# Moving 40 of 96 adaptive-modulation slots to GpSimd and ScalarE, and the first block's slots out of the weight ring

## The chip, the core and the metric

The kernel runs on one core of a Trainium2 chip. The metric is device time in microseconds (us). One core has TensorE (PE, matrix products), VectorE (DVE), ScalarE (ACT), GpSimd (POOL) and SyncE (SP, which here only issues DMAs). Each engine works through its own instructions in order and waits on semaphores that others raise.

## What is computed

Two transformer-like blocks on 256 tokens of width 2048, all in float32. The first has latent attention and a gated recurrence side by side, then a layer that gathers 128 rows of two 16384-row tables for each token ("peer"). The second has two layers, each scaled and shifted by vectors made from a condition:

```
def ada_params(cond, w, b):
    mod = jax.nn.silu(cond) @ w + b
    return jnp.split(mod, 3, axis=-1)
...
        sh_l, sc_l, g_l = ada_params(c, ada_w[layer], ada_b[layer])
        sh_c, sc_c, g_c = ada_params(c_ctx, ada_w[layer], ada_b[layer])
        xm_l = x_lat * (1.0 + sc_l) + sh_l
        xm_c = x_ctx * (1.0 + sc_c) + sh_c
```

`ada_w` is 2 x 2048 x 6144, that is 96 tiles of 128 x 2048 words (1 MB each). The change is only about these 96 matrix-vector tiles, called ada slots below.

## The kernel before

**Stages.** The head (0 to about 490 us) does the first block up to the peer layer: gemms in_q, in_kv, in_x, uq, ukv, gates, in_y, then attention, w_out, and the four chunks of pq. The row stage (to about 1858 us) gathers 512 peer rows of 1 MB, issued by POOL as indirect DMAs. The latent stage follows: chunks l_q, l_k, l_g, l_v, l_u, l_o, l_zp, l_z with the mLSTM between them, w_even (4 chunks), a layer norm, odd (12 chunks), w_odd (4 chunks).

**The ring.** All weights and all ada slots pass in one order through four places of 1 MB (`ring`, `RING = 4`). SP issues load n when load n-4 is released. A gemm slot is released by its last matmul; in the latent stage a slot is released by the instruction that makes the low part of its second piece; an ada slot by its dot product. `ADA_AT` says how many ada slots follow each gemm slot.

**Ada slots before.** DVE multiplies a slot by a broadcast row of the condition and sums it in one instruction (`ada_dots`, L1556, 128 x 2048). 32 slots of the first layer are dual: two rows (`COND1[0]`, `COND1[1]`), so two instructions. The 48 slots of layer 0 are done in the head: 8 before c_raw (the evacuated in_q and in_kv), 8 around in_x, 8 before the q/k work (`ukv`), 18 in w_out, 6 at pq. Of layer 1, 20 are done in l_q to l_v, 12 in w_even, 16 in odd.

**The split gemms** of the latent stage multiply in three passes with a high and a low part. A ring slot is two pieces. ACT copies a piece to its high part (`split_hi`, L1075), DVE (L1570) or, for l_u, l_o, l_zp and l_z, POOL (L599) subtracts it from the piece to get the low part, and PE (L699) uses both. There are four places for pieces. At the start of a group (x2T, yT, x3T) the transposed activations are split in the same way: ACT and POOL do the even units (L584), DVE the odd ones (L1529 from PSUM, L1537, L1538). From l_q 1 to l_v 0 DVE also runs four convolution units a chunk (L1910 to L1912, from PSUM).

**The head's order on DVE** (in order, one engine): ada dots, four norms of CQ and CKR (small L1490 to L1497), ada dots with the in_x copies (L1631) between, CQT and CKVT (L1638, L1646), on which PE's uq waits, 32 conv instructions (L1653, L1655), 8 ada dots, the q/k work (L1689 to L1704, `qk_ready`), the recurrence (L1709 to L1716, `scan_done`), and then the copies of the transposed rotary parts (L1721, L1722), on which the scores wait. POOL has three multiplications there: L549 (needed at L1713), L553 and L555.

Of the kernel before, what the change touches and what calls it, by code (L numbers as in the profile page):

```python
# [24 lines left out]
ALU = mybir.AluOpType  # L25
# [3 lines left out]
P = 128  # L29
D = 2048  # L30
S = 256
TT = S // P
# [15 lines left out]
RING = 4  # L48
# [17 lines left out]
def row_slot(n):  # L66
# [6 lines left out]
ADA_SEQ = [(0, _k, True) for _k in range(16)] + [(0, _k, False) for _k in range(32, 40)]  # L73
ADA_SEQ += [(0, _k, True) for _k in range(16, 20)] + [(0, 40, False)] + [(0, _k, True) for _k in range(20, 29)]
ADA_SEQ += [(0, 41, False)] + [(0, _k, True) for _k in range(29, 32)] + [(0, _k, False) for _k in range(42, 48)]
ADA_SEQ += [(1, _k, False) for _k in range(48)]

ADA_AT = {("in_q", 0): (1, 1, 1, 1), ("in_kv", 0): (1, 1, 1, 1), ("in_x", 0): (1, 1, 1, 1), ("in_x", 1): (1, 1, 1, 1),
          ("ukv", 3): (8,),
          ("w_out", 0): (1, 1, 1, 2), ("w_out", 1): (1, 1, 2, 1), ("w_out", 2): (1, 1, 1, 2), ("w_out", 3): (1, 1, 1, 0),  # L80
          (("pq", 0), 0): (2, 2, 1, 1)}
# [10 lines left out]
def ada_dots_until(n):  # L92

    return sum(2 if dual else 1 for _, _, dual in ADA_SEQ[:n])

# [36 lines left out]
class Plan:  # L132


    def __init__(self):
        self.unit, self.slot, self.release, self.loads = {}, {}, [], []
        self.used = self.piece_used = self.ada = 0
# [12 lines left out]
    def gemm_chunk(self, name, c, slots, units, width):  # L150
# [3 lines left out]
        for s in range(slots):  # L154
# [7 lines left out]
            self.ada_slots(ADA_AT.get((name, c), NO_ADA)[s])  # L162
# [5 lines left out]
    def ada_slots(self, count):  # L168

        for _ in range(count):  # L170
            n = self.ada
            self.ada += 1
            self.slot["ada", n] = len(self.loads)
            self.loads.append(("ada", n, 0, 2048))
            self.release.append((("ada_dot", ada_dots_until(n + 1)),))

    def split_chunk(self, name, c, units):
# [3 lines left out]
        for j in range(8):  # L181
# [4 lines left out]
            if j % 2:  # L186
# [3 lines left out]
                self.ada_slots(ADA_AT.get((name, c), NO_ADA)[j // 2])  # L190
# [18 lines left out]
def make_plan():  # L209
# [62 lines left out]
    assert p.ada == len(ADA_SEQ)  # L272
# [3 lines left out]
def build(nc, t, out):  # L276
    plan = make_plan()
    ctx = ExitStack()
    with ctx:
# [196 lines left out]
        ADA0_DOTS, ADA1_DOTS, GATE1_DOTS = ada_dots_until(48), ada_dots_until(80), ada_dots_until(96)  # L476


# [40 lines left out]
        def _(sp):  # L519
            sp.dma_start(x3[:, 0, :], t["x"][0:P, :]).then_inc(sem("x_loaded0"), 16)  # L520
            for n, (name, c, s, width) in enumerate(plan.loads):
# [3 lines left out]
                if name == "ada":  # L525
                    l, k, _ = ADA_SEQ[c]
# [16 lines left out]
        def _(pool):  # L543

            nc.gpsimd.memset(XR[:, :, 0:3], 0.0).then_inc(sem("padded"), 1)

            pool.wait_ge(sem("gates_done"), 1)
# [7 lines left out]
            nc.gpsimd.tensor_tensor(GA, II, II, ALU.mult).then_inc(sem("rec_sq"), 1)  # L555

# [44 lines left out]

            for name, c in LAT:
                if name != "l_g":
                    split_lo(name, c)
            whole_lo("yT", HI_Y, LO_Y, WHOLE_Y, range(0, 8, 2))
            for c in range(4):
                split_lo("w_even", c)
# [1735 lines left out]
```

## Time and profile before

| | us |
|---|---|
| median of 3 runs | 2818.37 (2816.67 to 2820.94) |
| the profiled execution | 2811.51 |
| its span on the core | 2809.7 |
| PE busy | 1957.0 (70%) |
| DVE busy | 1991.1 (71%) |
| ACT busy | 561.3 (20%) |
| POOL busy | 1019.0 (36%) |
| granted TensorE clock, mean | 0.882 |

The busy shares are means over three stages with different limits, so no engine "is" the bound; each stage has to be read by itself. Times of lines are from the span's start.

### The profile page before, as it was taken

The numbers are of one execution on the slowest core, as the hardware profiler recorded it, in microseconds if no ns is written. First come the engines' busy times: TensorE is split into PE (matmuls) and PEld (weight loads), VectorE is DVE, ScalarE is ACT, GpSimd is POOL, SyncE is SP. The second block draws the span as 40 slices with busy tenths as digits, with TensorE's granted clock in tenths as the row PEclk, the third lists the DMA queues.
The fourth block names the chain that finished last, engine by engine and source line by source line (L and its number), as shares of the span: only waits on it lengthen the run. The fifth ranks groups of instructions, "written<-read, shape, count | busy, mean of one in ns | idle before, by whom it ended". The sixth has DMA issues, their size and how long they took to land.

```text
span 2809.7 us, 20509 instructions
## 1 busy us (share of the span) xinstructions
PE 1957.0 (70%) x7600; PEld 1339.8 (48%) x7600; DVE 1991.1 (71%) x2461; ACT 561.3 (20%) x804; POOL 1019.0 (36%) x600
## 2 busy tenths in 40 slices
PE   6989898969201777777776000039899898799987
PEld 3748446855000222222222000039788777688865
DVE  6866775887898666444445999988664878666566
ACT  2043200010000000010000000023434343445432
POOL 0001000353587565554554888820066540000000
PEclk9989999989655999999999555569999999899998
DMA  7763585999999999999999999967744467587632
GB/s 278 283 234 120 214 320 201 385 400 421 422 409 422 421 421 422 422 422 421 421 422 422 422 422 422 422 268 282 276 148 145 140 253 286 217 293 287 213 137 103
DMA packets 123507, 887.56 MB, mean 316 GB/s; under 512 B 13840, under 2 KB 14352, under 8 KB 16528
## 3 DMA queue, kind: packets, MB, share of 16 engines
q0 software_dynamic: 73728, 536.90, 46.0%
q1 hardware_dynamic: 45792, 325.87, 31.3%
q10 hardware_dynamic: 3888, 23.49, 2.1%
q8 instruction: 60, 0.98, 0.1%
q14 instruction: 39, 0.32, 0.0%
HBM read 884.11 MB, written 2.10 MB: 315 GB/s over the span
## 4 chain that ended last, share of the span: by engine, by line
PE 41%; DMA 27%; POOL 14%; DVE 12%; issue 4%; ACT 1%; SPq 0%; DVEq 0%; ACTq 0%
PE psum L699 23%; DMA W<-in_peer_v,W 15%; POOL W L573 9%; PE psum L665 7%; POOL early_rows L573 6%; PE psum L641 4%; DMA early_rows<-in_peer_v,W 3%; PE psum L871 3%; DMA early_rows<-in_peer_u,W 3%; DMA W<-in_peer_u,W 3%; DMA ring<-in_ada 1%; PE psum L916 1%; DMA ring<-in_w_out 1%; DVE ring L1556 1%; DVE split L1570 1%
## 5 line engine op out<-in xcount | busy, mean ns | idle before, releaser
L699 PE MATMUL psum<-split,hi 128*128 128x512 f32 x1664 | 522.0, 395 | 27.0 <-DVE split L1570 19.7
L1895 DVE CUSTOM_DVE_ANT_0 W<-W,XN 128x2048 f32<-128x2048 f32 x150 | 340.7, 2291 | 215.3 <-DMA W<-in_peer_u,W 214.5
L871 PE MATMUL psum<-W,HT 128*128 128x512 f32 x624 | 287.4, 604 | 281.1 <-ACT HT L1275 182.3
L1075 ACT ACTIVATE split<-ring 128x1024 fp32r<-128x1024 f32 x272 | 283.1, 1057 | 426.1 <-PE psum L699 331.0
L699 PEld LDWEIGHTS psum<-split,hi 128*128 128x128 f32 x1664 | 317.0, 191 | 94.8 <-issue 24.3
L1570 DVE TENSOR_TENSOR split<-ring,split 128x1024 fp32r<-128x1024 f32 x208 | 250.6, 1223 | 151.7 <-ACT split L1075 150.9
L573 POOL DMA_INDIRECT W<-in_peer_u,W x150 | 217.6, 1450 | 367.4 <-DVEq L1877 235.0
L1895 DVE CUSTOM_DVE_ANT_0 early_rows<-early_rows,XN 128x2048 f32<-128x2048 f32 x106 | 241.0, 2291 | 137.5 <-DMA early_rows<-in_peer_u,W 136.3
L573 POOL DMA_INDIRECT W<-in_peer_v,W x154 | 277.3, 1801 | 165.0 <-PE psum L871 136.2
L871 PEld LDWEIGHTS psum<-W,HT 128*128 128x128 f32 x624 | 112.9, 190 | 455.6 <-issue 309.2
L665 PE MATMUL psum<-HT,ring 128*128 128x256 f32 x1280 | 289.4, 390 | 42.3 <-ACT HT L1239 22.3
L665 PEld LDWEIGHTS psum<-HT,ring 128*128 128x128 f32 x1280 | 250.5, 196 | 80.1 <-ACT HT L1239 22.5
L740 PE MATMUL psum<-cst,X 128*128 128x128 f32 x64 | 11.9, 374 | 339.9 <-DVEq L1973 323.7
L599 POOL TENSOR_TENSOR split<-ring,split 128x1024 fp32r<-128x1024 f32 x64 | 158.6, 2500 | 243.8 <-ACT split L1075 243.8
L871 PE MATMUL psum<-early_rows,HT 128*128 128x512 f32 x400 | 185.3, 606 | 66.0 <-DMA early_rows<-in_peer_v,W 66.0
L573 POOL DMA_INDIRECT early_rows<-in_peer_v,W x102 | 185.9, 1822 | 115.9 <-PE psum L871 92.2
L699 PE MATMUL psum<-split,lo_odd 128*128 128x512 f32 x512 | 200.5, 392 | 0.0
L1969 DVE SCALAR_TENSOR_TENSOR X<-W,X 128x2048 f32<-128x2048 f32 x76 | 178.7, 2352 | 10.6 <-DMA W<-in_peer_v,W 1.4
L573 POOL DMA_INDIRECT early_rows<-in_peer_u,W x106 | 142.8, 1347 | 99.4 <-DVE W L1895 71.4
L740 PEld LDWEIGHTS psum<-cst,X 128*128 128x128 f32 x64 | 11.5, 203 | 341.2 <-DVEq L1973 324.6
L1275 ACT ACTIVATE HT<-cst,W 128x128 f32<-128x128 f32 x128 | 51.0, 401 | 565.8 <-PE psum L871 565.8
L871 PEld LDWEIGHTS psum<-early_rows,HT 128*128 128x128 f32 x400 | 72.4, 191 | 178.6 <-ACT HT L1275 102.9
(317 smaller groups left out, 2806.8 us busy)
## 6 DMA issues: line engine op xcount, KB each, us to landing
ring<-in_ada SPq DMA_DIRECT2D x96, 1024.0 KB
ring<-in_odd SPq DMA_DIRECT2D x48, 1024.0 KB
ring<-in_w_out SPq DMA_DIRECT2D x16, 1024.0 KB
ring<-in_pq SPq DMA_DIRECT2D x16, 1024.0 KB
ring<-in_c_k SPq DMA_DIRECT2D x16, 1024.0 KB
ring<-in_c_v SPq DMA_DIRECT2D x16, 1024.0 KB
ring<-in_w_even SPq DMA_DIRECT2D x16, 1024.0 KB
ring<-in_w_odd SPq DMA_DIRECT2D x16, 1024.0 KB
```

The lines of the kernel that those rows point to most:

```text
L573: nc.gpsimd.indirect_dma_start(row, None, t["peer_" + table], bass.IndirectOffsetOnAxis(ap=EIDX[:, c:c + 1], axis=0),).then_inc(full, 16)
L599: nc.gpsimd.tensor_tensor(split[:, to + 1024:to + 2048], ring[:, at:at + 1024], split[:, to:to + 1024], ALU.subtract).then_inc(sem("lo_poo ...
L641: m = nc.tensor.matmul(o[tt][:, 0:width], lhs[:, k, tt * P:(tt + 1) * P], sl[:, kk * width:(kk + 1) * width], start=(k == 0), stop=(k == s ...
L665: m = nc.tensor.matmul(o[a][:, S * b:S * b + S], sl[:, kk * 512 + m4 * P:kk * 512 + m4 * P + P], rhs[:, k, :], start=(k == 0 and b == 0), ...
L699: m = nc.tensor.matmul(dst, lhs, rhs, start=(k == 0 and b == 0 and not (features and i % 2)), stop=(k == KD - 1 and b == 2 and not (featur ...
L871: m = nc.tensor.matmul(o[c], DIAG[j % DIAGS], row[:, 512 * c:512 * c + 512], start=(j == 0), stop=(j == P - 1))
L916: m = nc.tensor.matmul(o[:, 0:MD + 1], DEC[d][:, kt, tt * P:(tt + 1) * P], v, start=(n == 0), stop=(n == len(tiles) - 1))
L1075: A(split[:, 2048 * (n % PIECES):2048 * (n % PIECES) + 1024], ring[:, at:at + 1024], ACT.Copy)\
L1275: A(DIAG[j % DIAGS], IDENT, ACT.Copy, scale=PACT[:, j:j + 1]).then_inc(sem("diag_ready"), 1)
L1570: TT_(split[:, to + 1024:to + 2048], ring[:, at:at + 1024], split[:, to:to + 1024], ALU.subtract)\
L1895: V.tensor_tensor_reduce(out=row, in0=row, in1=xn3[:, tt, :], scale=1.0, scalar=0.0, op0=ALU.mult, op1=ALU.add, accum_out=PACT[:, c:c + 1])\
L1969: STT(x3[:, 1, :], row, PACT[:, P + j:P + j + 1], x3[:, 1, :], ALU.mult, ALU.add)\
```

## The change

The 96 slots are two lists. `ADA_DVE` (56 slots) stays with DVE. `ADA_POOL` (40 slots: 8 dual ones of the first layer, 32 single ones of the second) is multiplied on POOL with `tensor_tensor` (L585 of the changed kernel) and summed on ACT with an `activation` Copy that accumulates (L1191). As these sums lack the bias, POOL adds it afterwards (L593).

The 48 slots of the first layer leave the ring. 40 go to DVE through two places in turn, 8 to POOL through two places and a third for the product. POOL issues all these loads (L502), and load n for DVE waits until dot n-2 is done. The ring carries only weights in the head; in the latent stage it carries the same order of slots as before.

```diff
+ADA_POOL = [(0, _k, True) for _k in range(24, 32)] + [(1, _k, False) for _k in range(32)]
+FIRST_DVE, FIRST_POOL = 40, 8
+
+ADA_FIRST = {"in": 6, "in_x0": 3, "in_x1": 3, "ukv": 8, "w_out0": 4, "w_out1": 4, "w_out2": 4, "w_out3": 2, "pq": 6}
...
+        ADA_PLACE = {"dve": [EARLY_ROWS[:, 4096:6144], XN[:, 0:2048]], "pool": [X[:, 0:2048], XN[:, 2048:4096]]}
+        ADA_PRODUCT = X[:, 2048:4096]
...
+            def ada_loads(first, last):
+
+                for n in range(first, last):
+                    if n >= 2:
+                        pool.wait_ge(sem("ada_dot"), ada_dots_until(n - 1))
+                    if n == 21:
+                        wait_unit(pool, ("score", 2 * NH - 1))
+                    ada_load(pool, "dve", n)
...
+            ada_load(pool, "dve", 0)
+            pool.wait_ge(sem("xn_ready"), TT)
+            ada_load(pool, "pool", 0)
+            wait_unit(pool, ("xT", 7))
+            ada_load(pool, "dve", 1)
+            pool.wait_ge(sem("cond_ready"), 2)
+            for n in range(FIRST_POOL):
+                if n + 1 < FIRST_POOL:
+                    if n:
+                        pool.wait_ge(sem("ada_sum"), ada_sums_until(n))
+                    ada_load(pool, "pool", n + 1)
+                if n:
+                    pool.wait_ge(sem("ada_sum"), ada_sums_until(n) - 1)
+                ada_product(ADA_PRODUCT, n, 0, COND1[0])
+                ada_loads(min(2 * n + 2, 14), min(2 * n + 3, 14))
+                ada_product(ada_place("pool", n)[0], n, 1, COND1[1])
+                ada_loads(min(2 * n + 3, 14), min(2 * n + 4, 14))
+            pool.wait_ge(sem("ada_bias"), 2)
+            ada_biases(0, 24, 32, 2)
+            ada_loads(14, 21)
             pool.wait_ge(sem("gates_done"), 1)
...
+            ada_loads(21, FIRST_DVE)
...
             for name, c in LAT:
+                ada_products(sum(ADA_AT.get((name, c), NO_ADA)))
                 if name != "l_g":
                     split_lo(name, c)
             whole_lo("yT", HI_Y, LO_Y, WHOLE_Y, range(0, 8, 2))
+            pool.wait_ge(sem("cond_ready"), 4)
             for c in range(4):
+                ada_products(sum(ADA_AT["w_even", c]))
                 split_lo("w_even", c)
...
+            ada_sums(2)
             for name, n, dst, s0 in (("in_q", QL, CQ, 4), ("in_kv", KVL, CKR, 6)):
...
+                ada_sums(1 if name == "in_q" else 5)
```

On POOL in the head, the changed kernel first; X, XN and early_rows are the places outside the ring, and the products read early_rows, where the two condition rows lie:

```order
L570 MEMSET W 128x8x3
L502 DMA early_rows<-in_ada 128x2048
L502 DMA X<-in_ada 128x2048
L502 DMA XN<-in_ada 128x2048 x2
L585 ISA
L585 TENSOR_TENSOR X<-X,early_rows 128x2048
L502 DMA early_rows<-in_ada 128x2048
L585 TENSOR_TENSOR X<-X,early_rows 128x2048
L502 DMA XN<-in_ada 128x2048
L502 DMA X<-in_ada 128x2048
L585 TENSOR_TENSOR X<-XN,early_rows 128x2048
```

and the same place before:

```order
L545 MEMSET W 128x8x3
L549 ISA
L549 TENSOR_TENSOR W<-W 128x2048
L553 TENSOR_TENSOR W<-W 128x2048
L555 TENSOR_TENSOR W<-W 128x2048
```

Products and loads alternate, and the old L549 now stands behind 16 products and 21 loads for DVE.

On ACT in the head, before the evacuations of in_q (128x512) and in_kv, in the changed kernel:

```order
L1180 ACTIVATE early_rows<-early_rows 128x2048 x2
L1191 ACTIVATE X,ada<-X 128x2048 x3
L1191 ACTIVATE XN,ada<-XN 128x2048
L1199 ACTIVATE W,stat<-psum 128x512
L1201 ACTIVATE W<-psum 128x512
L1199 ACTIVATE W,stat<-psum 128x512
L1201 ACTIVATE W<-psum 128x512
L1191 ACTIVATE X,ada<-X 128x2048 x2
L1199 ACTIVATE W,stat<-psum 128x256
```

Four sums come ahead of in_q's evacuation and two ahead of in_kv's; before there were none.

On POOL between the split of x2T and the pieces of l_u (the changed kernel; before, the second line was not there):

```order
L653 TENSOR_TENSOR lo_even<-W,hi 128x512 x4
L585 TENSOR_TENSOR ring<-ring,XN 128x2048 x20
L668 TENSOR_TENSOR split<-ring,split 128x1024 x64
L653 TENSOR_TENSOR lo_y<-W,hi_y 128x512 x4
L585 TENSOR_TENSOR ring<-ring,XN 128x2048 x12
```

20 products now follow the split of x2T and 12 the split of yT. On DVE the dots between the pieces are gone.

## Rows read from the trace of the kernel before

**Rows 1.** Stretches: us; busy PE, PEld, DVE, ACT, POOL; clock, DMA share, GB/s.

```profile
146.00:268.00 122.00, 108.43 (x432) 79.27 (x432) 85.68 (x151) 42.60 (x73) 13.04 (x3) 0.93 0.53 191
...
440.00:590.00 150.00, 121.19 (x575) 105.32 (x574) 113.49 (x288) 17.57 (x33) 35.98 (x26) 0.92 0.83 328
...
590.00:1858.00 1268.00, 599.44 (x1472) 265.50 (x1472) 907.53 (x874) 65.81 (x146) 787.55 (x487) 0.80 1.01 419
...
2289.00:2379.00 90.00, 89.29 (x383) 71.94 (x384) 76.09 (x75) 32.09 (x33) 0.00 (x0) 1.00 0.87 327
```

**Rows 2.** PE's waits in the head: for what, us in total, times, longest.

```profile
PE psum L665 <- DMA ring<-in_in_x: 5.7, 2, 3.6
...
PE psum L665 <- DMA ring<-in_in_y: 10.5, 1, 10.5
...
PE psum L641 <- DMA ring<-in_w_out: 4.1, 4, 2.0
...
PE psum L665 <- DMA ring<-in_pq: 3.8, 1, 3.8
```

**Rows 3.** Timeline of POOL and DVE: start, us, line, operation, [idle before].

```profile
192.17 4.91 POOL L549 TENSOR_TENSOR W<-W 128x2048 f32<-128x2048 f32 x1 [191.30 <-ACTq L1127]
...
192.84 6.38 DVE L1556 CUSTOM_DVE_ANT_0 ring<-ring,early_rows,col 128x2048 f32<-128x2048 f32 x1
...
259.46 4.53 POOL L553 TENSOR_TENSOR W<-W 128x2048 f32<-128x2048 f32 x1 [62.38 <-ACTq L1148]
...
264.06 3.60 POOL L555 TENSOR_TENSOR W<-W 128x2048 f32<-128x2048 f32 x1
```

**Rows 4.** Timeline: POOL's low parts at 2195 and small DVE operations beside them.

```profile
2195.03 21.00 POOL L599 TENSOR_TENSOR split<-ring,split 128x1024 fp32r<-128x1024 f32 x8 [17.95 <-ACT split L1075]
...
2209.02 2.33 DVE L1492 TENSOR_SCALAR stat<-stat 128x4 int32<-128x4 int32 x1
...
2216.08 0.16 DVE L1496 TENSOR_TENSOR stat<-stat 128x4 f32<-128x4 f32 x1
```

**Rows 5.** Timeline of DVE in the head.

```profile
35.96 2.35 DVE L1556 CUSTOM_DVE_ANT_0 early_rows<-ring,early_rows,col 128x2048 f32<-128x2048 f32 x1 [0.30 <-DVE W L1612]
...
203.69 1.75 DVE L1689 TENSOR_TENSOR W<-W 128x1536 f32<-128x1536 f32 x1
...
259.56 0.42 DVE L1721 COPY XN<-psum 64x256 f32<-64x256 f32 x1 [9.66 <-PE psum L785]
```

**Rows 6.** DVE's waits from 35 to 204 us.

```profile
DVE ring L1556 <- DMA ring<-in_ada: 18.9, 4, 15.7
...
DVE early_rows L1556 <- DMA ring<-in_ada: 16.5, 12, 3.0
```

**Rows 7.** Timeline: POOL issues the first peer row, DVE starts on it.

```profile
490.90 1.12 POOL L573 DMA_INDIRECT W<-in_peer_u,W  x1 [223.23 <-DVEq L1877]
...
498.95 2.29 DVE L1895 CUSTOM_DVE_ANT_0 W<-W,XN 128x2048 f32<-128x2048 f32 x1 [8.40 <-DMA W<-in_peer_u,W]
```

**Rows 8.** DMA issues: queue, count, KB each, median us to landing.

```profile
W<-in_ln_g ACTq DMA_DIRECT2D x2, 1024.0 KB, 4.3
```

**Rows 9.** Chain of waits at the start: start, us, what.

```profile
1.18 10.80 DMA col<-in_cols
```

**Rows 10.** Timeline of ACT: one accumulating pass over 128x2048.

```profile
13.88 1.89 ACT L1093 ACTIVATE W<-X 128x2048 f32<-128x2048 f32 x1
```

**Rows 11.** Timeline (POOL, PE) and chain where the two split groups start.

```profile
1868.97 1.27 POOL L584 TENSOR_TENSOR lo_even<-W,hi 128x512 fp32r<-128x512 f32 x1 [0.51 <-ACT hi L1057]
...
1874.75 68.13 PE psum L699 x552
...
2289.71 0.70 PE L699 MATMUL psum<-split,hi_y 128*128 128x512 f32 x2 [2.04 <-DVE split L1570]
```

**Rows 12.** Groups by form, 1898 to 1967 us: count, busy us, mean ns.

```profile
L1570 DVE TENSOR_TENSOR split<-ring,split 128x1024 fp32r<-128x1024 f32 x22 | 25.9, 1220 | 3.1 <-ACT split L1075 3.0
...
L1912 DVE SCALAR_TENSOR_TENSOR W<-psum,col,W 128x255 f32<-128x255 f32 x12 | 5.8, 483 | 0.4
```

More of the change, by code:

```diff
@@ L92, in ada_dots_until, with ada_sums_until @@
 def ada_dots_until(n):
-    return sum(2 if dual else 1 for _, _, dual in ADA_SEQ[:n])
+    return sum(2 if dual else 1 for _, _, dual in ADA_DVE[:n])
+def ada_sums_until(n):
+    return sum(2 if dual else 1 for _, _, dual in ADA_POOL[:n])
 LAT = (("l_q", 0), ("l_q", 1), ("l_k", 0), ("l_k", 1), ("l_g", 0), ("l_v", 0), ("l_v", 1), ("l_u", 0), ("l_u", 1),
@@ L161, in gemm_chunk, with ada_slots @@
                 self.release.append((self.full(self.unit[name, (c + 1) * units - 1]),))
[L162 removed]
+            if name == "l_g":
+                self.ada_slots("pool", ADA_AT["l_g", 0][s])
     def full(self, u):
         return f"bank_full{u % BANKS}", u // BANKS + 1
[L168 removed]
+    def ada_slots(self, eng, count):
         for _ in range(count):
[L171 to L175, printed above, removed]
+            n = self.ada[eng]
+            self.ada[eng] += 1
+            self.slot["ada_" + eng, n] = len(self.loads)
+            self.loads.append(("ada_" + eng, n, 0, 2048))
+            self.release.append((("ada_dot", ada_dots_until(n + 1)) if eng == "dve" else ("ada_sum", ada_sums_until(n + 1)),))
     def split_chunk(self, name, c, units):
@@ L1097, in _, with ada_sums @@
                 A(COND1[n], COND1[n], ACT.Silu).then_inc(sem("cond_ready"), 1)
+            ada_next = [0]
+            def ada_sums(count):
+                for n in range(ada_next[0], ada_next[0] + count):
+                    l, k, dual = ADA_POOL[n]
+                    for i in range(1 + dual):
+                        act.wait_ge(sem("ada_product"), ada_sums_until(n) + i + 1)
+                        place = ADA_PRODUCT if dual and not i else ada_place("pool", n)[0]
+                        A(place, place, ACT.Copy, accum_out=ada_v[:, l, k, i:i + 1]).then_inc(sem("ada_sum"), 1)
+                ada_next[0] += count
+            ada_sums(2)
             for name, n, dst, s0 in (("in_q", QL, CQ, 4), ("in_kv", KVL, CKR, 6)):
@@ L1547, in ada_dots @@
                     ada_done[0] += 1
-                    l, k, dual = ADA_SEQ[n]
-                    at = plan.slot["ada", n]
-                    dve.wait_ge(sem(f"slot_full{at % RING}"), 16 * (at // RING + 1))
-                    w_ = ring[:, 2048 * (at % RING):2048 * (at % RING) + 2048]
-                    rows = COND1 if n < 48 else [COND_LAT[(n >= 68) + (n >= 80)]]
+                    l, k, dual = ADA_DVE[n]
+                    w_, full, value = ada_place("dve", n)
+                    dve.wait_ge(full, value)
+                    rows = COND1 if n < FIRST_DVE else [COND_LAT[2]]
                     if dual and n:
@@ L1787, in _ @@
                 if i % 2 == 0:
-                    ada_dots(sum(ADA_AT["w_out", i // 2]))
+                    ada_dots(ADA_FIRST[f"w_out{i // 2}"])
                 wait_unit(dve, ("w_out", i))
```

100 lines of the change are left out of this document (70 added, 30 removed).

## The prediction, made before the changed kernel ran

> **What bounds the kernel now.** Read the busy time by stretch first [rows 1]. From 590 to 1858 us DMA is at a share of 1.01 and moves 419 GB/s: the row stage is bound by the transfer of rows, its bytes do not change, and whatever shifts its start shifts its end. From 2289 to 2379 PE is busy 89.29 of 90 us: w_even is bound by PE, and the dots there cost nothing as long as the low parts come in time. In the head PE is busy 108.43 of 122 and 121.19 of 150 us, so the head is PE with gaps. Then read what ends these gaps [rows 2]: in_x waits 5.7 us for its slots, in_y 10.5, w_out 4.1, pq 3.8. These are weights that stand in the ring behind ada slots. That is all that freeing the ring can give back at most, 24.1 us. DVE had slack as well: it waited 18.9 + 16.5 us for ada slots [rows 6] and 9.66 us for PE before it copied the rotary parts [rows 5].
>
> The third reading decides. POOL's L549 begins at 192.17; a dot that takes 2.35 us alone [rows 5] begins at 192.84 and takes 6.38 [rows 3]. So the dot stood still for 4.0 us, until POOL was done. At 2195 POOL does eight low parts in 21.0 us, and DVE's operations on 4 words take 2.33 us each, against 0.16 once POOL has stopped [rows 4]. In both places the two engines take turns, one instruction each, and the one that waits does nothing. The Trainium skill (SBUF — State Buffer, section on the two separate sides) speaks against the change in the same way: whichever of GpSimd and a DVE operation with two SBUF inputs starts first has the shared pair of ports for its whole instruction, and the other is blocked. The trace agrees with it in these rows.
>
> **The price of a product.** A 128x2048 product of two different tensors on POOL takes 4.53 us with DVE nearly idle, L553; L549's 4.91 contains a wait [rows 3]. I take 4.5 us; below it lies 3.6, L555, which reads only one tensor, above it 4.9 [rows 3]. A product reads two, as L553 does. The dot that it replaces took 2.35. So a slot that leaves DVE frees it for 2.35 us and can hold it up for 4.5. It holds up nothing only while DVE is idle or reads PSUM: I take the latter from the conv units, which I cost as running beside a product.
>
> **Head, on DVE.** Before, 35.96 to 203.69 is 167.7 us [rows 5]: 40 dots (94.0), waits for slots 35.4 [rows 6], the standstill 4.0, and so 34.3 of other work. Afterwards there are 32 dots in this part (12 dual slots, 8 single): 75.2. There are 16 products, 72.0 us, of which 2.5 run beside copies from PSUM, so 69.5 held up. They really meet: POOL's loads for DVE are queued between the products and wait for dots, and the products' next loads wait for ACT's sums, so the two engines advance in step, two slots of DVE to two products. ACT sums for 1.9 us a time [rows 10] and evacuates in_kv only after six sums; c_raw comes some 3 us after the sixth slot instead of before it. Last, the eight single slots before the q/k work go through two places: a dot done, 1.1 us to issue [rows 7], the landing, the next dot. For the landing I take 5 us, between 4.3 for a lone transfer of 1 MB [rows 8] and 8.05 from issue to use of the first gathered row [rows 7]. A pair of slots takes 8.4 us instead of 4.7, three times: 11 us of waits. Sum 34.3 + 75.2 + 69.5 + 3 + 11 = 193.0, DVE reaches the q/k work 25.3 us later. L549, now behind all this on POOL, stands in the q/k work and holds it up 4.5. Against this stand the 9.66 us of slack. Scores start 25.3 + 4.5 - 9.7 = **+20 us** late. PE is no longer the limit there: uq would start some 18 us late, since CQT comes late, while in_y's wait of 10.5 is gone, so PE is ready before DVE.
>
> A price that only a page gives: by the Trainium skill (DMA: Bandwidth & Descriptors, anatomy of one DMA from GpSimd), 2.0 us plus bytes over 436 GB/s makes 4.4 us for such a load, and by it the waits would be 9 us and the head +18; no row here shows a plain load issued by POOL.
>
> **Head, after attention.** w_out and pq have no ada slots in their ring now, and DVE has 26 dots (61 us) to fit into the 118 us of w_out: their waits of 4.1 and 3.8 go, nothing is late next. **-8**. POOL must have issued its last load before it can issue rows; its wait is for a dot that is done before the first top-k, so nothing. **Start:** POOL's first load is a third queue beside X and the columns, on which the first ACT instruction waits 10.80 us [rows 9]; 1 MB more at 422 GB/s is at most 2.5 us, **+1**. The row stage starts 13 us late.
>
> **Start of l_q.** POOL ends its part of x2T at 1870.2, and the ring's two ada slots landed long ago. So it multiplies at once, twice, 9.0 us, while DVE has a cast, two subtractions and the first two low parts to do, each now one turn behind. 1.1 us of this is beside a PSUM read. PE, which starts at 1874.75 [rows 11], starts **+8** late.
>
> **l_q to l_v.** A chunk of l_q takes PE 192 x 68.13/552 = 23.7 us [rows 11]. DVE needs 8 x 1.22 for low parts and 4 x 1.45 for conv units [rows 12], and with three products of which 1.5 us each run beside conv units 15.6 + 9.0 = 24.6. That is 1 us too much in three or four chunks. Behind l_g, where PE already waited for a load, a release now takes 4.5 + 1.9 instead of 2.35, about 4 us later. Ends: 0, if the four places for pieces absorb all of it, and 15, if DVE meets every product fully. I take **+6**. The dots that left DVE give back nothing, since PE waited for loads there, not for dots.
>
> **w_even.** The same at yT: PE starts at 2289.71 [rows 11], two products stand before the first low part, **+9**. Then ports: 8 x 1.22, two two-input updates of X (0.7 each) and 13.5 of products make 24.7 us a chunk, against 90/4 = 22.5 of PE: 2.2 a chunk, three of four times, less what the places absorb, **+5** (ends 0 and 10).
>
> odd, w_odd and the norms are untouched; the bias additions are small.
>
> **Sum.** 20 - 8 + 1 + 8 + 6 + 9 + 5 = +41. Against the profiled execution's own 2811.5 that is 2852.5. The median before is 6.9 above that execution, so the forecast is 2859.4, say 2859 us.
>
> **Rivals.**
> The ports are not what holds DVE up, and the change is *faster*. Then 69.5 and 3 vanish from the DVE sum, DVE is 47 us early instead of late, PE is the limit, and its waits of 24.1 us go, with some 3 in the latent stage: 2791 us. For it speaks that both engines take turns only in few places of this trace; against it that they do so wherever they meet, [rows 3] and [rows 4]. The point from which it decides: with 16 products, a standstill of under 69.5 - 20 = 49.5 us, 3.1 us a product, leaves attention on time.
>
> The holds are real but slack swallows much of them. A product costs 3.6 us: 14 us less in the head, and 7 less at the two starts and in the chunks; and the four piece places absorb the 11 us of excess within chunks. That is +9, 2827 us. For it speaks that ACT runs ahead by four pieces (11 us of PE); against it 4.53 in the one clean row.
>
> POOL is slower still. Products of 4.9 us (+7 in the head, +8 behind) and landings of 8.05 us (+9): 2883 us. For it speaks that the peer rows' issues and dots disturb each other; against it that in the head DMA is far from full.
>
> **Chances.** Forecast 0.60, slack 0.17, faster 0.15, slower still 0.08. The forecast's own range is 2840 to 2880 from the ends given above. The range that should hold 8 times in 10 takes in the slack case and most of the slow one: 2808 to 2890, and leaves out the faster one. 0.2% is 5.6 us, about what a measurement of this kernel tells from no change. Faster by more: 0.14; within it: 0.04; slower by more: 0.82.
>
> **What would show each step.** Dots in the head of 6.8 us where a product runs, and 2.3 where none does; sixteen products between 38 and about 180 us; in_kv evacuated at about 91 instead of 77; PE's uq at about 165 instead of 147; no wait of in_y for DMA; DVE at the q/k work at about 229; scores at about 288 instead of 268; no waits for DMA in w_out and pq; the first peer row at about 503; PE's first latent product 8 us further behind x2T's transposes than now, the same in w_even; chunks of w_even of 24 us. It is wrong if dots keep 2.35 us beside products, or if a chunk of w_even stays at 22.3 us.

## The result, and the profile after

The changed kernel takes 2867.52 us (median of 4 runs, 2861.73 to 2869.65) against 2819.36 for the kernel before (4 runs, 2816.67 to 2820.94): 1.0169 of it, with a 95% interval of 1.0151 to 1.0186. It is slower by 48 us; the prediction was 2859, with a range of 2808 to 2890. The profiled executions are 2861.73 (span 2859.9) and 2811.51 (span 2809.7), 50.2 us apart, and these two traces are compared here.

The span falls apart at marks that both timelines have: DVE's first dot, its first q/k instruction, the first copy of a transposed rotary part, the first matmul of w_out and the first transpose of fT, the first and the last peer row that POOL issues, and the first matmuls of the split groups. What lies between two marks, in us:

| stretch | before | after | difference | predicted |
|---|---|---|---|---|
| start to first dot | 35.96 | 38.27 | +2.3 | +1 |
| first dot to q/k work | 167.73 | 191.18 | +23.5 | +25.3 |
| q/k work to rotary copies | 55.87 | 46.34 | -9.5 | -9.7 + 4.5 |
| attention, to w_out | 47.47 | 46.94 | -0.5 | 0 |
| w_out | 123.88 | 118.85 | -5.0 | -4.1 |
| to the first peer row | 59.99 | 53.70 | -6.3 | -3.8 |
| peer rows | 1345.86 | 1345.71 | -0.1 | 0 |
| last row to l_q | 37.99 | 45.36 | +7.4 | +8 |
| l_q to the end of l_z | 404.62 | 422.76 | +18.1 | +6 |
| to w_even | 10.34 | 18.84 | +8.5 | +9 |
| w_even | 89.85 | 102.51 | +12.7 | +5 |
| the rest, to DVE's last instruction | 426.76 | 426.12 | -0.6 | 0 |
| all | 2806.32 | 2856.58 | +50.3 | +41 |

The stretches as the profile groups them (columns as in [rows 1], where their partners stand; w_even has moved to 2328):

```profile
146.00:268.00 122.00, 101.61 (x392) 73.20 (x392) 100.62 (x139) 44.84 (x68) 35.49 (x18) 0.91 0.57 209
440.00:590.00 150.00, 126.53 (x608) 110.85 (x608) 117.56 (x300) 16.26 (x32) 36.28 (x28) 0.92 0.77 304
590.00:1858.00 1268.00, 599.21 (x1472) 265.01 (x1472) 907.98 (x877) 70.20 (x155) 798.70 (x489) 0.80 1.01 420
2328.00:2430.00 102.00, 95.22 (x383) 75.04 (x384) 78.44 (x50) 52.12 (x54) 51.26 (x11) 0.95 0.77 286
```

The row stage is what it was, bound by the transfer of rows. In w_even PE, busy 89.29 of 90 us before, now has 7 us of gaps and a granted clock of 0.95 instead of 1.00.

PE's waits from 30 to 600 us, of the kernel after (for what, us in total, times, longest), answer to [rows 2]:

```profile
PE psum L724 <- DVEq L1765: 28.2, 1, 28.2
...
PE psum L868 <- DVE XN L1836: 4.5, 1, 4.5
```

No wait for DMA is left: all 24.1 us of [rows 2] are gone, as the change wants. In their place PE waits 28.2 us once, for DVE, before uq.

What DVE does there is read from the timeline of DVE and POOL after (start, us, line, operation), which answers to [rows 3]:

```profile
83.56 5.73 POOL L585 TENSOR_TENSOR X<-X,early_rows 128x2048 f32<-128x2048 f32 x1
84.86 6.59 DVE L1669 CUSTOM_DVE_ANT_0 XN<-XN,early_rows,col 128x2048 f32<-128x2048 f32 x1
...
92.86 4.53 POOL L585 TENSOR_TENSOR X<-XN,early_rows 128x2048 f32<-128x2048 f32 x1
...
93.86 0.16 DVE L1607 TENSOR_SCALAR stat<-stat 128x1 f32<-128x1 f32 x1
94.06 3.37 DVE L1609 TENSOR_TENSOR stat<-stat 128x1 f32<-128x1 f32 x1
...
159.76 8.98 POOL L585 TENSOR_TENSOR X<-X,early_rows 128x2048 f32<-128x2048 f32 x2
...
163.18 14.67 DVE L1767 TENSOR_SCALAR W<-W,col 128x256 f32<-128x256 f32 x1 [0.15 <-DVE W L1760]
...
168.70 4.53 POOL L585 TENSOR_TENSOR X<-XN,early_rows 128x2048 f32<-128x2048 f32 x1
...
173.19 4.50 POOL L585 TENSOR_TENSOR XN<-XN,early_rows 128x2048 f32<-128x2048 f32 x1
```

A dot beside a product takes 6.59 us, alone 2.35. At 92.86 a product runs undisturbed for 4.53 us: a DVE instruction with one input passes it in 0.16 us, the next one, with two inputs of one word each, stands until the product ends. At 163.18 a conv instruction of 0.41 us takes 14.67, behind the products: it stood until four of them, one already running, were through. The same instruction stands for 14.66 to 14.68 us in all five traces with this head.

The timeline at the start of l_q, of the kernel after (DVE, POOL, and PE's first matmul; in brackets the wait ahead of it), answers to [rows 11]:

```profile
1874.47 9.59 POOL L585 TENSOR_TENSOR ring<-ring,XN 128x2048 f32<-128x2048 f32 x2
1874.82 4.88 DVE L1652 TENSOR_TENSOR lo_even<-W,hi 128x512 fp32r<-128x512 f32 x1
...
1880.77 3.58 DVE L1651 CAST hi<-W 128x512 fp32r<-128x512 f32 x1
...
1884.99 3.49 DVE L1683 TENSOR_TENSOR split<-ring,split 128x1024 fp32r<-128x1024 f32 x3
...
1886.35 0.55 PE L782 MATMUL psum<-hi,split 128*128 128x256 f32 x1 [15.04 <-DVE split L1683]
```

A subtraction of 0.69 us and a cast of 0.43 each stand until the product beside them ends, and PE starts 7.4 us later after the last row than before.

Last the middle of w_even, where 12.7 us are lost (timelines of POOL, DVE, PE, SP's queue and ACT, kernel after):

```profile
2396.30 4.64 POOL L585 TENSOR_TENSOR ring<-ring,XN 128x2048 f32<-128x2048 f32 x1 [3.40 <-DMA ring<-in_ada]
...
2397.20 0.69 DVE L2283 TENSOR_TENSOR W<-psum,W 128x512 f32<-128x512 f32 x1
2397.92 3.57 DVE L2286 SCALAR_TENSOR_TENSOR X<-X,W 128x512 f32<-128x512 f32 x1
...
2402.25 9.02 DVE L1683 TENSOR_TENSOR split<-ring,split 128x1024 fp32r<-128x1024 f32 x4
...
2402.28 5.63 POOL L585 TENSOR_TENSOR ring<-ring,XN 128x2048 f32<-128x2048 f32 x1 [1.35 <-DMA ring<-in_ada]
...
2409.05 0.73 PE L782 MATMUL psum<-split,hi_y 128*128 128x512 f32 x2 [2.39 <-DVE split L1683]
...
2409.07 0.33 SPq L558 DMA_DIRECT2D ring<-in_w_even  x1
...
2413.93 1.06 ACT L1158 ACTIVATE split<-ring 128x1024 fp32r<-128x1024 f32 x1 [8.27 <-DMA ring<-in_w_even]
```

Read it from the top. The product at 2396.30 lets the instruction pass that reads PSUM (L2283, 0.69 us) and holds the update of X between two SBUF tensors (3.57 instead of 0.69). The next product lands on four low parts, 9.02 us instead of 4.9. PE runs dry for 2.39 us; and since a weight slot is released by these low parts, SP issues the next load only at 2409.07, and ACT has its piece at 2413.93. Two stretches of 5 us after that gap show what else it cost (columns as above):

```profile
2408.00:2413.00 5.00, 3.95 (x11) 3.13 (x12) 3.27 (x3) 0.00 (x0) 0.00 (x0) 0.69 0.58 203
2413.00:2418.00 5.00, 5.00 (x22) 4.00 (x22) 2.36 (x2) 3.91 (x4) 1.55 (x1) 0.97 0.99 418
```

The granted clock stands at the lower of its levels (1.2 in place of 2.4 GHz) for part of the first stretch, after PE has started again, and PE does 11 matmuls in it; in the second it does 22.

### The profile page after: what moved, and what is told of

Read it like the earlier page. It is cut to its first block, busy times and chain, and to the rows that moved or that the text cites. A ratio compares the mean times of both kernels' runs of the same rounds, so it can differ in the third digit from the quotient of the medians.

```text
span 2859.9 us, 20562 instructions
## 1 busy us (share of the span) xinstructions
PE 1962.1 (69%) x7600; PEld 1345.0 (47%) x7600; DVE 2037.1 (71%) x2365; ACT 652.9 (23%) x900; POOL 1292.7 (45%) x698
## 4 chain that ended last, share of the span: by engine, by line
PE 34%; DMA 24%; DVE 21%; POOL 15%; issue 6%; ACT 2%; DVEq 0%; ACTq 0%; SPq 0%; POOLq 0%
PE psum L782 20%; DMA W<-in_peer_v,W 13%; POOL W L642 9%; POOL early_rows L642 6%; PE psum L748 4%; PE psum L724 4%; DVE split L1683 4%; DMA early_rows<-in_peer_u,W 4%; DMA early_rows<-in_peer_v,W 3%; PE psum L954 2%; DMA W<-in_peer_u,W 2%; DVE early_rows L1669 1%; PE psum L999 1%; DMA XN<-in_ada 1%; DVE W L1767 1%
## 5 line engine op out<-in xcount | busy, mean ns | idle before, releaser
L1683 DVE TENSOR_TENSOR split<-ring,split 128x1024 fp32r<-128x1024 f32 x208 | 325.3, 1587 | 195.2 <-ACT split L1158 193.7
L748 PE MATMUL psum<-HT,ring 128*128 128x256 f32 x1280 | 279.1, 381 | 22.3 <-ACT HT L1338 22.3
L748 PEld LDWEIGHTS psum<-HT,ring 128*128 128x128 f32 x1280 | 244.1, 191 | 55.9 <-ACT HT L1338 22.5
L585 POOL TENSOR_TENSOR ring<-ring,XN 128x2048 f32<-128x2048 f32 x32 | 156.9, 4907 | 129.4 <-DMA ring<-in_ada 129.4
L642 POOL DMA_INDIRECT early_rows<-in_peer_u,W x106 | 149.2, 1408 | 97.5 <-DVE W L2009 69.2
L2083 DVE SCALAR_TENSOR_TENSOR X<-W,X 128x2048 f32<-128x2048 f32 x76 | 178.7, 2352 | 10.6 <-DMA W<-in_peer_v,W 1.4
```

The costliest lines, as they stand in the source:

```text
L585: nc.gpsimd.tensor_tensor(out, place, row, ALU.mult).then_inc(sem("ada_product"), 1)
L642: nc.gpsimd.indirect_dma_start(row, None, t["peer_" + table], bass.IndirectOffsetOnAxis(ap=EIDX[:, c:c + 1], axis=0),).then_inc(full, 16)
L748: m = nc.tensor.matmul(o[a][:, S * b:S * b + S], sl[:, kk * 512 + m4 * P:kk * 512 + m4 * P + P], rhs[:, k, :], start=(k == 0 and b == 0), ...
L1683: TT_(split[:, to + 1024:to + 2048], ring[:, at:at + 1024], split[:, to:to + 1024], ALU.subtract)\
L2083: STT(x3[:, 1, :], row, PACT[:, P + j:P + j + 1], x3[:, 1, :], ALU.mult, ALU.add)\
```

## The experiments

Nine variants ran, A and B twice each. A takes the head's products back, B those of the second block, C both; D, E and F shorten the products; G and H move them; I is a better version of C. In the diffs only the lines that make the difference are shown. D, E, F and H ran once, and so did A and B the first time.

**A. The first block back on DVE**, in two places outside the ring; the second block as in the change:

```diff
-ADA_POOL = [(0, _k, True) for _k in range(24, 32)] + [(1, _k, False) for _k in range(32)]
-FIRST_DVE, FIRST_POOL = 40, 8
+ADA_POOL = [(1, _k, False) for _k in range(32)]
+FIRST_DVE, FIRST_POOL = 48, 0
```

> The eight slots of the first block go back to DVE; all 48 of that block stay outside the ring, in two places that GpSimd loads. The second block is multiplied on GpSimd as in the change. Theory (a product on GpSimd makes DVE's two-input instructions wait for its whole length): in the head the 69.5 us held up and ACT's sums are gone, 16 dots (38 us) come back, and with two places a slot whose two dots take 4.7 us is loaded again in 0.6 + 5 to 7 us, so DVE waits some 1 us per dual slot and 2 per single one. DVE is at the q/k work at 200 to 210 us (229 in the change, 204 before), in_x and in_y don't wait for slots, w_out and pq give back 11 us as in the change: first peer row at 478 to 488 us (495 in the change), and the time is 2842 to 2852, since the second block still costs 46 to 47. Rival (what costs in the head is the loading through two places, not the products): q/k work stays at 225 or later, with waits of DVE for the places of 40 us and more, and the time stays at 2858 or above.

> The first block back on DVE in two places outside the ring, the second block on GpSimd as in the change: the earlier single look (2860.1), now timed. By the stages of that look the head gives 7.5 us and the second block costs 56, 23 of it within w_even where the change's own profile shows 12.7 with the same code. If the price of w_even differs from run to run (how loads, products and low parts meet), the times spread by 5 us or more; median 2850 to 2862, 1.012 to 1.016 of before.

Measured: 2860.14 the first time, which missed the expected 2842 to 2852 and lies in the rival's range; timed 2849.05 (4 runs, 2844.4 to 2850.9), 1.0118 of before (1.0094 to 1.0141), just under the second expectation. The rival's mechanism is out all the same: the q/k work starts at 205.1 and 200.8, as the theory had it, and the first peer row comes at 483.4 and 472.9, the second earlier than expected. It is the second block that did not follow: w_even took 112.8 and 108.8 us, with the code that takes 102.5 in the change. Its price differs from execution to execution; what decides it was not found.

**B. The second block back on DVE**, the head as in the change, first run once and then timed:

```diff
-ADA_DVE += [(1, _k, False) for _k in range(32, 48)]
-ADA_POOL = [(0, _k, True) for _k in range(24, 32)] + [(1, _k, False) for _k in range(32)]
+ADA_DVE += [(1, _k, False) for _k in range(48)]
+ADA_POOL = [(0, _k, True) for _k in range(24, 32)]
```

> The 32 slots of the second block go back to DVE, in the ring as before; the head is that of the change. Theory: all four costs behind the row stage (start of l_q 7, l_q to l_v 18, start of w_even 9, w_even 13 us) hang on the products, so from the last peer row to the end it takes what it took before (969.6 us within 2), and the time is 2811.5 + 4.4 = 2814 to 2818. l_q starts 38 us after the last peer row instead of 45, w_even takes 90 us instead of 102.5 and its granted clock stays at 1.00. Rival (the head leaves something behind, such as another phase of the ring or the load order, that slows the later groups): 2825 or more.

> The second block back on DVE, the head as in the change: the same kernel as the earlier single look (2826.0), now timed. Its head was 10 us slower than in the change's profile with the same code, all of it between the rotary copies and w_out, where the granted clock was 0.65 in place of 0.86. If that was the clock's chance state of one execution, the times spread over some 10 us and the median lies between 2815 and 2826, 0.999 to 1.003 of before: the part of the change in the head is worth about nothing by itself. Otherwise (the slower clock belongs to this code) all runs are at 2824 to 2828.

Measured: 2826.01 the first time, above the expected 2814 to 2818 and at the rival's number; timed 2825.41 (10 runs, 2817.05 to 2832.81), 1.0026 of before (1.0012 to 1.0040). The rival, that the head slows the later groups, is out: from the last row to the end the two profiles take 969.1 and 969.9 us, before took 969.6; w_even is 89.84 in both. So everything lost behind the row stage belongs to the products there. The head was dearer than in the change's own profile: the first peer row came 16.1 and 14.1 us after before's, not 4.4. Most of that is attention, 55.6 and 53.0 us against 46.9. One stretch of 18 us in it and the 24 us ahead, in the first run of B and then in the change (columns as above):

```profile
262.40:286.40 24.00, 12.50 (x67) 10.09 (x67) 18.99 (x30) 13.15 (x21) 8.11 (x2) 0.70 0.09 39
286.40:304.40 18.00, 17.89 (x52) 11.61 (x53) 6.26 (x26) 6.91 (x25) 0.00 (x0) 0.50 0.00 0
```

```profile
260.80:284.80 24.00, 12.38 (x75) 10.18 (x73) 18.94 (x30) 13.15 (x21) 8.11 (x2) 0.79 0.13 45
284.80:302.80 18.00, 16.02 (x85) 10.66 (x85) 10.44 (x46) 10.63 (x40) 0.00 (x0) 1.00 0.00 0
```

The same code, and in one the clock stands at the lower level for all 18 us, so that PE gets through 52 matmuls instead of 85. In the 24 us ahead of them PE is busy for half of the time in both traces, and the clock is already 0.70 in one and 0.79 in the other. The times of B spread over 16 us, and the median lies at the upper end of what was expected.

**C. Both back on DVE**: only the places outside the ring are left of the change, no product on POOL.

```diff
-ADA_POOL = [(0, _k, True) for _k in range(24, 32)] + [(1, _k, False) for _k in range(32)]
+ADA_POOL = []
...
-FIRST_DVE, FIRST_POOL = 40, 8
+FIRST_DVE, FIRST_POOL = 48, 0
```

> All 96 slots are dotted on DVE as before; only the 48 of the first block are taken out of the ring into two places that GpSimd loads. No product on GpSimd. If the two gains and costs add up, it is the sum of the other two runs: row stage 5 to 15 us earlier than before, nothing changed behind it, 2797 to 2808 in the profiled run, 0.995 to 0.999 of before: the part of the change that pays. Rival (DVE waits for two places as long as PE waited for the ring): 2808 to 2818, no difference.

Measured: 2804.9 us (9 runs, 2796.51 to 2813.85), 0.9955 of before (0.9937 to 0.9973). This is the part of the change that pays, 13 us. C also shows its limit. DVE's waits from 30 to 195 us in C, and the same from 298 to 432 beside w_out:

```profile
DVE early_rows L1628 <- DMA early_rows<-in_ada: 18.0, 7, 4.7
DVE early_rows L1628 <- DMA XN<-in_ada: 10.1, 5, 4.0
DVE XN L1628 <- DMA XN<-in_ada: 3.2, 3, 2.6
```

```profile
DVE early_rows L1628 <- DMA early_rows<-in_ada: 16.0, 8, 4.6
DVE early_rows L1628 <- DMA XN<-in_ada: 15.3, 7, 3.4
```

That is 31 us each time, and w_out takes 133 us instead of 124 (A's two traces, with the same head, have 25 and 20 us of such waits beside w_out, which takes 127 and 122). The DMA issues in the profile of the change (queue, count, KB each, median us to landing; C's own has 6.7) say why:

```profile
early_rows<-in_ada POOLq DMA_DIRECT2D x23, 1024.0 KB, 7.0
```

The two dots of the other place, 4.7 us, don't cover a landing of 7.

**D. Products of 128 columns.** All 48 products stay where they are, with their loads, waits and ACT's full sums, but 15/16 of each is left out, so that the results are not those of the kernel (ACT's sum is also scaled by 0.01, not shown):

```diff
-                nc.gpsimd.tensor_tensor(out, place, row, ALU.mult)
+                nc.gpsimd.tensor_tensor(out[:, 0:128], place[:, 0:128], row[:, 0:128], ALU.mult)
```

> The changed kernel, but each of GpSimd's 48 products multiplies 128 of its 2048 columns (the other 15/16 of these products are left out, and ACT's sum is scaled by 0.01); loads, waits, order and ACT's 48 full sums stay. Theory: nothing holds DVE up any more. Head: DVE has 75 us of dots and 34 of other work, PE is the limit there, first peer row at 470 to 480 us (495 in the change, 491 before); start of l_q, w_even and the groups within 3 us each of before; time 2785 to 2800. Rival one (ACT's sums and the ring slots that are held until them): the groups of the second block stay 20 us or more longer than before, w_even over 97 us, time 2820 or more. Rival two (only the head is held up by ports): head as the theory, second block as rival one, about 2830.

Measured: 2786.93 us. The q/k work starts at 194.56 and the first peer row is issued at 465.78, 9 and 25 us before the kernel before. l_q starts 38.17 us after the last row (before 37.99), l_q to the end of l_z takes 404.58 (404.62), w_even 91.37 (89.85). PE's only wait for DVE up to the q/k work, in that run:

```profile
PE psum L724 <- DVEq L1765: 2.9, 1, 2.9
```

28.2 us have become 2.9. ACT's sums, the longer hold of ring slots, the loads by POOL and the order of everything are as in the change, and behind the last row they cost 2 us together, where the full products cost 46. So nearly all of the loss hangs on how long a product lasts. Both rivals fall. In the head the hold itself can be read: the 32 dots ahead of the q/k work are busy for 124.0 us in the change and 80.3 in D (75.2 at 2.35 each), while DVE's waits for loads are 15.5 and 32.4. The dots of the change, from 38.2 to 229.45 us (columns: line, engine, operation, count, busy us, mean ns, idle before):

```profile
L1669 DVE CUSTOM_DVE_ANT_0 early_rows<-early_rows,col 128x2048 f32<-128x2048 f32 x16 | 58.7, 3693 | 8.4 <-DMA early_rows<-in_ada 7.8 <-DVE W L1726 0.3 <-DVE W L1737 0.3
L1669 DVE CUSTOM_DVE_ANT_0 XN<-XN,early_rows,col 128x2048 f32<-128x2048 f32 x10 | 47.4, 4741 | 7.7 <-DMA XN<-in_ada 7.7
L1669 DVE CUSTOM_DVE_ANT_0 early_rows<-XN,early_rows,col 128x2048 f32<-128x2048 f32 x6 | 17.9, 2992 | 0.0
```

In the groups D shortens two things at once: how long a product holds DVE up, and how much longer an ada slot stays in the ring. No run separates them there.

**E and F. Products of 1024 and 1536 columns.** The same edit with these widths; E leaves out half of each product and F a quarter:

```diff
-                nc.gpsimd.tensor_tensor(out, place, row, ALU.mult)
+                nc.gpsimd.tensor_tensor(out[:, 0:1024], place[:, 0:1024], row[:, 0:1024], ALU.mult)
```

> As the run with 128 columns, but each of GpSimd's 48 products multiplies 1024 of 2048 columns (the other half of these products is left out, ACT's sum scaled by 0.01), so a product takes some 2.3 us. The prediction put the point from which products delay attention at 3.1 us each. Theory (cost only where the hold passes a slack): the head is as with 128 columns, q/k work at 195 to 200 us and first peer row within 8 us of that run's 466; two products ahead of the first low parts cost 4 to 5 us at l_q and again at w_even; within the groups under 5 us, since a chunk of w_even needs 18 us of DVE and PE 22.5. Time 2793 to 2808. Rival (each us of product costs the same wherever it stands): the mean of 2787 and 2862, 2824.

> As the runs with 128 and 1024 columns, now 1536 of 2048 (a quarter of the products is left out), so a product holds DVE some 3.4 us. It tells whether the stage time within the groups follows the mean load of DVE or what meets at one place. A chunk of w_even needs 9.8 us of low parts, 1.4 of updates of X and 10.2 of products there, 21.4 us against PE's 22.5. Theory one (mean load decides): w_even 90 to 93 us, as with 1024 columns (91.9), and l_q to l_v within 4 us of before. Theory two (bursts decide: products that stand one behind the other just where DVE has the updates between two chunks, and then a late slot, a late load and a lower clock): w_even 95 to 101 us, l_q to l_v 8 us or more over before. Head, either way: near the break-even of 3.1 us, q/k work at 205 to 218 us.

Measured: 2804.65 us, inside what was expected and far from its rival's 2824, and 2826.93. The groups of the second block's products in the three traces (columns: line, engine, operation, count, busy us, mean ns, idle before), 1024, 1536 and all 2048 columns:

```profile
L585 POOL TENSOR_TENSOR ring<-ring,XN 128x1024 f32<-128x1024 f32 x32 | 85.1, 2662 | 161.7 <-DMA ring<-in_ada 161.7
```

```profile
L585 POOL TENSOR_TENSOR ring<-ring,XN 128x1536 f32<-128x1536 f32 x32 | 119.7, 3742 | 139.7 <-DMA ring<-in_ada 139.7
```

```profile
L585 POOL TENSOR_TENSOR ring<-ring,XN 128x2048 f32<-128x2048 f32 x32 | 156.9, 4907 | 129.4 <-DMA ring<-in_ada 129.4
```

| mean of a product, us | first dot to q/k | rotary copies against before | start of l_q | l_q to l_z | start of w_even | w_even |
|---|---|---|---|---|---|---|
| 0.62 (D) | 157.1 | -18.7 | 38.2 | 404.6 | 10.7 | 91.4 |
| 2.66 (E) | 161.8 | -13.9 | 41.1 | 406.9 | 14.5 | 91.9 |
| 3.74 (F) | 176.4 | +1.4 | 43.1 | 407.5 | 16.7 | 96.2 |
| 4.91 (after) | 191.2 | +16.2 | 45.4 | 422.8 | 18.8 | 102.5 |

The starts grow with the product from the first microsecond on, since nothing covers them there. The head and the groups do not: from D to E the head grows by 4.7 us although its 16 products grew by 33 (16 times the difference of the means), then by 14.6 and 14.8 for 17 and 19 more. Attention is on time at a product of some 3.6 us by these means, which contain POOL's waits for its turn; by the length of undisturbed products (2.4 us in E, 3.5 in F) it is some 3.4, where the prediction said 3.1. The question of F stays half open. W_even at 96.2 fits theory two: with 3.5 a chunk needs 21.7 us of DVE against PE's 22.5, and yet PE has 3.0 us of gaps in w_even (93.17 us busy), where E has none. But l_q to l_z at +2.9 fits theory one.

**G. The first products moved behind the first low parts**, in l_q and in w_even:

```diff
+                if (name, c) == LAT[0]:
+                    pool.wait_ge(sem("lo_dve"), plan.piece_lo[plan.piece[name, c, 3]][1])
                 ada_products(sum(ADA_AT.get((name, c), NO_ADA)))
...
+            pool.wait_ge(sem("lo_dve"), plan.piece_lo[plan.piece["w_even", 0, 3]][1])
             for c in range(4):
                 ada_products(sum(ADA_AT["w_even", c]))
```

> The changed kernel with one thing moved: GpSimd's first products of l_q and of w_even wait until DVE has done the first four low parts there. Theory: the starts cost 7.4 and 8.5 us because two products stand in front of low parts on DVE. Then l_q starts 38 us after the last peer row (45 in the change) and PE waits 2 to 4 us for the first low part of w_even instead of 10.5; of these 16 us some comes back, since the slots of these products are released some 6 us later: 2846 to 2857. Rival (the starts are late for another reason, such as the transposes or ACT): starts as in the change, 2861 to 2869.

Measured: 2873.51 us (4 runs, 2870.65 to 2880.45), 1.0202 of before (1.0185 to 1.0219). The starts do what the theory says: l_q 38.0 us after the last row, w_even 10.3 after the gemm ahead of it, both as before the change. But l_q to l_z now takes 427.3 us and w_even 114.6: what the starts give back, 15.9 us, the groups take (4.6 and 12.1). The expected 2846 to 2857 is missed: not some, but all of it came back. A product that starts later keeps its ring slot longer, and the later loads come later: ACT waits 40.2 us for weights within w_even here, 31.7 in the change and 22.7 before.

**H. The products of w_even spread**, each behind the low parts of the pieces loaded ahead of it:

```diff
-                ada_products(sum(ADA_AT["w_even", c]))
+                for i in range(3):
+                    pool.wait_ge(sem("lo_dve"), plan.piece_lo[plan.piece["w_even", c, 2 * i + 1]][1])
+                    ada_products(1)
```

> The changed kernel with the 12 products of w_even spread: the one of a slot waits until DVE has done the low parts of the two pieces loaded ahead of it. Theory one (what costs is that products meet the updates of X and the first low parts of a chunk): PE waits 2 to 4 us for the first low part instead of 10.5, and w_even takes 92 to 98 us instead of 102.5. Theory two (each product costs its turn wherever it stands, and a slot that is multiplied later holds the ring longer): the start is early, but w_even takes 105 to 118 us, and the time is 2858 to 2872 as in the change.

Measured: 2859.29 us; w_even starts 10.7 us after the gemm ahead of it and then takes 107.7. Theory one, 92 to 98 us, is out, and the number is theory two's. More it doesn't say: with the products unmoved the same group took 102.5 (change), 108.8 and 112.8 us (A), and a turn on the ports and a slot held longer are not told apart.

**I. C with four places** for the first 16 slots and three for the rest, in parts of X and XN that are free at the time:

```diff
+        ADA_PLACES = [EARLY_ROWS[:, 4096:6144], X[:, 0:2048], XN[:, 0:2048], XN[:, 2048:4096], COND1[1], COND_JUNK]
+        ADA_USE = [n % 4 for n in range(16)] + [(0, 2, 3)[n % 3] for n in range(16, 42)] + [(0, 4, 5)[n % 3] for n in range(42, 48)]
```

> All slots on DVE and the first block's outside the ring, as in the run with two places; now four places for the first 16 slots (one more in X, one more in XN) and three for the rest. In the run with two places DVE waited 31 us for loads ahead of the q/k work and 31 us more beside w_out, where PE then waited 20 us at its end. If that is what is left of the loading: q/k work at 184 to 194 us, w_out takes 119 to 122 us (133 with two places), first peer row at 463 to 474 us (485 with two, 491 before), time 2786 to 2796, 0.989 to 0.993 of before. Rival (DMA or PE is the limit there and the places only move the waits): 2798 to 2808, as with two places.

Measured: 2781.97 us (4 runs, 2780.7 to 2782.44), 0.9869 of before (0.9853 to 0.9886), below the expected 2786 to 2796. DVE's waits for loads from 30 to 182 us in this run:

```profile
DVE XN L1640 <- DMA XN<-in_ada: 6.9, 4, 2.6
...
DVE early_rows L1640 <- DMA early_rows<-in_ada: 2.3, 1, 2.3
```

9 us instead of 31. The q/k work starts at 180.0, w_out takes 119.2 us, the first peer row is issued at 461.9, 29 us before that of the kernel before, and everything behind it takes what it took. It beats both kernels.

## Why the prediction was right, and where its steps were off

The direction and the cause were right, and the time fell where it was forecast: 2859 against 2867.5, inside the forecast's own range of 2840 to 2880. That the sum came so near is in part luck, since two misses point opposite ways: between the two profiles the head cost 4.4 us where 13 were said, and the second block 46.7 where 28 were said. Going by its steps:

- **The ports.** Dots of 6.6 us beside a product, 2.35 alone, and D confirms it: with short products 75 us go, and the 2786.9 that are left lie near the 2791 that the prediction gave for products that hold up nothing. The Trainium skill (SBUF — State Buffer, section on who interferes with whom) sorts the rows above as they came out: it says that a DVE instruction with at most one SBUF input, outside its two-port modes, does not contend with GpSimd, that copies, casts and `tensor_scalar` can enter such a mode, and that a second SBUF input does contend. The trace agrees: L2283 (one input from PSUM) passed in 0.69 us, L1609 and L2286 (two inputs) were held, and so were L1651, a cast, and L1767, a `tensor_scalar` over 256 words, while L1607, the same operation on one word, passed in 0.16.
- **The turns.** The prediction had the engines take turns, one instruction each. At 163.18 they did not take turns: one conv instruction stood for 14.67 us while POOL ran the rest of one product and three more. In the sum it did not show, because the prediction had charged 69.5 us for all the products anyway: first dot to q/k work took 191.2 us against 193.0. Two terms of that sum were off by a few us and cancelled in part: DVE waited 15.5 us for loads where 11 were said, and the holds come to some 66 us where 69.5 were said (48.8 on the 32 dots, 14.2 on that conv instruction, 3.2 on L1609, and 2.8 of it by L549).
- **POOL's L549** (now L617) was to hold up the q/k work by 4.5 us. It fell into the last dot ahead of it, inside the 191.2. The slack before the rotary copies gave back 9.5 us (said: 9.66). Attention came 16.2 us late, said 20 + 1.
- **What the ring can give back**, at most 24.1 us by the prediction, was counted from PE's waits alone. In I, without products and with enough places, the first peer row comes 29.0 us earlier, since DVE's own waits for slots shrink too.
- **w_out and pq** gave back 11.3 us, said 8. The trace of before showed 4.1 and 3.8 us of waits for DMA there, and the chunks ended faster by more than that.
- **The row stage** started 4.4 us late instead of 13. The change's profile is the kindest of five executions of this head: with the same code the first peer row came 4.4 (change), 16.1 and 14.1 (B), 11.0 (G) and 5.6 us (H) later than before's, 10.2 in the mean. More than half of what three of them lost against the change's is attention (50.3 to 55.6 us against 46.9), in B at the lower clock; the prediction had no step for that.
- **The two starts**, +8 and +9, measured 7.4 and 8.5.
- **The step that failed is the pace of the groups**: l_q to l_v, said +6 with an end of 15, measured 18.1 (up to l_z); w_even, said +5 with an end of 10, measured 12.7, and 18 to 25 in A, G and H. First, the prediction had no term for the clock. Set beside each other for l_q to l_z and for w_even, before and after:

```profile
1874.80:2279.40 404.60, 387.41 (x2108) 334.82 (x2108) 282.66 (x342) 153.10 (x163) 161.55 (x66) 0.97 0.57 206
...
2289.70:2379.60 89.90, 89.84 (x384) 72.03 (x384) 75.99 (x74) 31.66 (x32) 0.00 (x0) 1.00 0.87 327
```

```profile
1886.30:2309.10 422.80, 392.18 (x2107) 338.01 (x2108) 284.90 (x302) 189.10 (x201) 248.21 (x84) 0.96 0.54 197
...
2327.90:2430.50 102.60, 95.72 (x384) 75.14 (x384) 79.05 (x50) 52.12 (x54) 51.26 (x11) 0.95 0.77 286
```

PE does the same matmuls (384 in w_even) in 95.72 us instead of 89.84, and 392.18 instead of 387.41: 10.7 of the 30.8 us lost in the groups are matmuls at the lower clock. It does not stand behind every gap. Stretches of w_even that begin with its late start and that hold the gaps of 0.74 and 1.93 us at 2352 and 2378:

```profile
2327.90:2332.90 5.00, 4.95 (x15) 3.98 (x16) 3.31 (x3) 0.00 (x0) 0.00 (x0) 0.65 0.58 193
...
2352.00:2357.00 5.00, 4.25 (x19) 3.36 (x19) 5.00 (x3) 2.95 (x3) 4.00 (x1) 1.00 0.39 121
...
2377.00:2382.00 5.00, 3.50 (x10) 2.76 (x11) 4.97 (x4) 2.55 (x3) 3.69 (x1) 0.72 0.30 72
```

Second, the gaps themselves, the other 20.1 us, where 11 were said. In w_even they are 6.8 us, three times the predicted excess of 2.2 us a chunk. In l_q and l_k PE's gaps are 7.5 us against 0.9 before, and in l_v 14.2 against 7.5, where a late release was said to cost some 4. A longer product is not the reason: the mean of 4.91 us in the ring stages contains POOL's waits for its turn, and where a product ran undisturbed it took about 4.5. What the excess per chunk leaves out is what F shows: products that meet DVE's work at one place open a gap although the chunk as a whole has room. And in A, G and H, with products of the same length, w_even has gaps of 11 to 17 us.

Of the rivals, "faster" (products don't hold DVE) is out by D. "Slack swallows much" needed a product of 3.6 us; F, near it, took 2826.9 against a median of 2816.9 for before, +10 where this rival had +9, so its size was about right and its condition was not met. "POOL slower still" was half met at most: landings of loads issued by POOL had a median of 7.0 us, but products took 4.9 only with POOL's own waits in them, and first dot to q/k work stayed at 191.2 us.

## What to carry to other kernels

Before work goes from DVE to GpSimd, count the GpSimd time that will fall beside DVE's work on SBUF (two inputs, or a copy, cast or `tensor_scalar`): here DVE lost nearly that much (66 of some 72 us in the head), whatever its busy share was. Split a change that does two things: here the places outside the ring gave 0.9955 alone and 0.9869 with enough of them, hidden under the 1.0169 of the whole. And gaps where PE runs at full clock cost more than their length: in w_even 6.8 us of them, with the late start, came with 5.9 us more of the same matmuls.

## What the runs showed of the hardware that was not expected

- A DVE instruction of 0.41 us can stand for 14.67: four products of POOL, one behind the other, ran through ahead of it, in each of five traces, and in F, with products of 3.5 us, it stood for 10.34. At 1874.82 a subtraction came in between two such products (4.88 us). Among the dots of the head the program itself keeps products apart, since POOL waits for a dot before its next load. What decides who comes next was not found.
- The same code in the same place ran 18 us at a granted clock of 0.50 in one execution and at 1.00 in another, and attention took 55.6 and 46.9 us (B against the change). Ahead of it PE had been busy for half of 24 us in both; what decided it was not found.
- A load of 1 MB issued by POOL had landed 7.0 us later in the median, where the prediction took 5 from the 4.3 of [rows 8], the shortest landing of its size before.
